# Layer norms, position add and state recurrence of a 512-token network rearranged

**Profile.** The page is one execution under the profiler, slowest core; times in us unless marked ns, Lnnn a source line. Parts: engine busy times, 40 slices in busy tenths (PEclk is TensorE's granted clock), DMA queues, the critical chain, the costliest instruction groups (busy, mean ns, idle before and its releaser), DMA issues.

```text
span 2864.0 us, 35211 instructions
## 1 busy us (share of the span) xinstructions
PE 2705.4 (94%) x12840; PEld 2252.6 (79%) x12840; DVE 1474.2 (51%) x2214; ACT 913.8 (32%) x1445; POOL 968.8 (34%) x623
## 2 busy tenths in 40 slices
PE   7999999899999999999999899999999999779998
PEld 6878787587888777888787798878888978577787
DVE  5555545655656545344545476443334565834443
ACT  3222224444312124222224565342222232133222
POOL 1978754003679514323524010450000321210310
PEclk9999999988999999899999999899999786759999
DMA  6344445002534462334432210363332245324231
GB/s 173 96 132 138 127 119 156 15 19 59 153 111 139 132 141 81 110 113 129 148 91 77 80 44 1 109 164 97 98 98 84 94 121 123 134 70 121 67 96 59
DMA packets 435041, 295.07 MB, mean 103 GB/s; under 512 B 28947, under 2 KB 414794, under 8 KB 431466
## 3 DMA queue, kind: packets, MB, share of 16 engines
q1 hardware_dynamic: 416810, 212.38, 26.3%
q0 software_dynamic: 18112, 81.08, 9.7%
HBM read 274.07 MB, written 22.50 MB: 104 GB/s over the span
## 4 chain that ended last, share of the span: by engine, by line
PE 75%; DVE 9%; issue 5%; ACT 4%; POOL 4%; DMA 3%; DVEq 0%; SPq 0%; ACTq 0%; POOLq 0%
PE ps L725 54%; PE ps L741 3%; PE ps L889 2%; DVE wl L1882 2%; PE ps L828 2%; ACT wh L1407 2%; PE ps L1314 1%; PE ps L1358 1%; PE ps L1010 1%; PE ps L880 1%; DVE NS L2490 1%; PE ps L898 1%; PE ps L1210 1%; PE ps L834 1%; PE ps L1187 1%
## 5 line engine op out<-in xcount | busy, mean ns | idle before, releaser
L1882 DVE TENSOR_TENSOR wl<-raw,wh 128x1024 fp32r<-128x1024 f32 x370 | 612.9, 1657 | 1015.3 <-ACT wh L1407 1012.2
L1407 ACT ACTIVATE wh<-raw 128x1024 fp32r<-128x1024 f32 x385 | 407.8, 1059 | 1384.4 <-PE ps L725 1293.1
L725 PE MATMUL ps<-XH,wh 128*128 128x512 f32 x1872 | 738.6, 395 | 15.1 <-DVE wl L1882 15.1
L725 PE MATMUL ps<-XH,wl 128*128 128x512 f32 x1872 | 731.8, 391 | 0.0
L725 PE MATMUL ps<-XL,wh 128*128 128x512 f32 x1872 | 731.6, 391 | 0.0
L725 PEld LDWEIGHTS ps<-XH,wh 128*128 128x128 f32 x1872 | 352.9, 189 | 99.7 <-DVE wl L1882 22.4
L725 PEld LDWEIGHTS ps<-XH,wl 128*128 128x128 f32 x1872 | 353.0, 189 | 74.2 <-issue 1.9
L725 PEld LDWEIGHTS ps<-XL,wh 128*128 128x128 f32 x1872 | 353.0, 189 | 73.7
L725 PE MATMUL ps<-HH,wh 128*128 128x512 f32 x704 | 281.5, 400 | 9.1 <-DVE HL L1901 8.6
L725 PE MATMUL ps<-HL,wh 128*128 128x512 f32 x704 | 277.9, 395 | 0.0
L725 PE MATMUL ps<-HH,wl 128*128 128x512 f32 x704 | 277.6, 394 | 0.0
(11 more groups left out here) (452 smaller groups left out, 3856.6 us busy)
## 6 DMA issues: line engine op xcount, KB each, us to landing
raw<-in_ffn_w_gu SPq DMA_DIRECT2D x176, 512.0 KB, 3.9
raw<-in_ffn_w_down SPq DMA_DIRECT2D x64, 512.0 KB, 4.1
AW<-in_ada_w POOLq DMA_DIRECT2D x24, 1024.0 KB, 7.2
raw<-in_ffn_w_down SPq DMA_DIRECT2D x32, 384.0 KB, 3.5
BS<-s_b POOLq DMA_DIRECT2D x12, 1024.0 KB, 5.2
raw<-in_odd_w_in SPq DMA_DIRECT2D x24, 512.0 KB, 3.7
raw<-in_even_w_in SPq DMA_DIRECT2D x22, 512.0 KB, 4.1
raw<-in_w_out SPq DMA_DIRECT2D x16, 512.0 KB, 4.7
```

What stands on the lines that cost most here:

```text
L725: mm = pe.matmul(ps[:, p % 4, 0:n], w[:, p % 2, k * P:(k + 1) * P], x[:, k, 0:n], start=(k == 0 and a == 0), stop=(k == nk - 1 and a == 2))
L1407: act.activation(wh[:, p % 2, :], raw[:, p % 4, :], ACT.Copy).then_inc(w_hi, 1)
L1882: dve.tensor_tensor(wl[:, p % 2, :], raw[:, p % 4, :], wh[:, p % 2, :].bitcast(F32), ALU.subtract).then_inc(w_lo, 1)
```

**Old kernel.**

| what | value |
|---|---|
| median of 3 runs | 2850.06 us (2845.78 to 2853.98) |
| profiled execution's own time | 2866.02 us |
| span of the profile | 2864.0 us |
| TensorE matmul busy | 2705.4 us (94%) |
| TensorE weight load busy | 2252.6 us (79%) |
| VectorE busy | 1474.2 us (51%) |
| ScalarE busy | 913.8 us (32%) |
| GpSimd busy | 968.8 us (34%) |
| chain that ended last | PE 75%, DVE 9%, issue 5%, ACT 4%, POOL 4%, DMA 3% |

**Task.**

```python
def layer_norm(x, g, b):
    mu = jnp.mean(xf, -1, keepdims=True)
    var = jnp.mean(jnp.square(xf - mu), -1, keepdims=True)
    return ((xf - mu) * lax.rsqrt(var + LN_EPS) * g + b).astype(x.dtype)
...
        x = layer_norm(DN_ALPHA * x + mix, ln_g[layer, 1], ln_b[layer, 1])
        x = layer_norm(DN_ALPHA * x + 0.5 * swiglu(x, ffn_w_gu[layer, 1], ffn_w_down[layer, 1]),
                       ln_g[layer, 2], ln_b[layer, 2])
...
def rmsnorm(x, g):
    y = xf * lax.rsqrt(jnp.mean(xf * xf, axis=-1, keepdims=True) + EPS)
    return (y * g.astype(jnp.float32)).astype(x.dtype)
...
    xl = x + sincos_2d(n_tok, x.shape[-1]).astype(x.dtype)[None]
...
def _linear_recurrence(e1, e2):
    a1, b1 = e1
    a2, b2 = e2
    return a2 * a1, a2 * b1 + b2
```

**Modification.**

- Token sums: the product with the ones is turned round (32 columns of ones stationary, the data moving), so that the sums of each block of 128 tokens lie along the free axis on 32 partitions of their own. MEAN, VAR, ROOT and RSTD become 128x128 tiles (128x4 before). The spread multiplies by a column of the identity.
- The sum of ACC is taken inside the last down-projection panel (running_sum), the mean is spread by itself before the reciprocal root is known, and VectorE subtracts the mean before it scales.
- The early shift of the ffn stages comes behind the second panel (SHIFT_AT 1, before 2), and `down` adds its panel before it makes the next low part of the weights.
- At ffn3's end the affine step goes from VectorE to ScalarE (scale) and GpSimd (adding SCT); ScalarE squares for the even norm in between; the context products come behind both spreads, each half of one with a matmul `keep_warm` whose result is not used.
- The recurrence's states are laid out chunk first, and each step is done as two chains of half the groups, six instructions instead of three. All gelu calls come behind the last state copies.

```diff
-        NEGSQ, VAR, ROOT, RSTD, SHIFTED, SPARE = (ST[:, 4 * i:4 * i + 4] for i in range(6))
+        SPARE = ST[:, 0:1]
+        MEAN, NEGSQ, VAR, ROOT = (NS[:, 2, i * P:(i + 1) * P] for i in range(4))
+        RSTD = NS[:, 4, 0:P]
+        QUARTERS = tuple(slice(32 * b, 32 * b + 32) for b in range(TT))
...
-            H = pb("H", [P, 2, S5G, NCL + 1])
-            UT = H[:].rearrange("p r g c -> p (r g c)")[:, 0:6 * T].rearrange("p (j t c) -> p j t c", j=6, t=L)
+            H = pb("H", [P, NCL + 1, 2, S5G])
...
-        SHIFT_AT = {"ffn0": 2, "wo0": 2, "ffn1": 2, "ffn2": 2, "wo1": 3, "ffn3": 2}
+        SHIFT_AT = {"ffn0": 1, "wo0": 2, "ffn1": 1, "ffn2": 1, "wo1": 3, "ffn3": 1}
...
+                    if within is not None and k == nk - 1:
+                        within()
...
-                    panel(stage, j, 0, hi, lo, nk)
+                    panel(stage, j, 0, hi, lo, nk, within=(lambda: running_sum(stage)) if stage in SHIFT_AT and j == KD - 1 else None)
...
-                    mm = pe.matmul(ps[:, bank, b:b + 1], src[:, b * P:(b + 1) * P], ONES[:, 0:1], start=first and b == 0, stop=last and b == TT - 1)
+                    mm = pe.matmul(ps[QUARTERS[b], bank, 0:P], ONES[:, 0:32], src[:, b * P:(b + 1) * P], start=first, stop=last)
                 return mm
 
             def spread(bank, src):
 
                 for b in range(TT):
-                    mm = pe.matmul(ps[:, bank, b * P:(b + 1) * P], src[:, b:b + 1].broadcast_to([P, P]), IDENT[:], start=True, stop=True)
-                return mm
+                    mm = pe.matmul(ps[:, bank, b * P:(b + 1) * P], IDENT[:, 32 * b:32 * b + 1].broadcast_to([P, P]), src, start=True, stop=True)
+                mm.then_inc(ln_spread, 1)
+
+            def running_sum(stage):
+
+                pe.wait_ge(ln_acc, 7 * LN_NO[stage] + 7)
+                token_means(5, ACC[:], True, False)
 
             def norm(stage, beside=nothing):
 
                 no, last = LN_NO[stage], COUNT[stage] - 1
-                pe.wait_ge(ln_acc, 7 * no + 7)
-                token_means(5, ACC[:], True, False)
...
+                pe.wait_ge(ln_s, no + 1)
+                spread(S_BANK.get(stage, 7), MEAN)
                 pe.wait_ge(rstd_ready, ROOT_NO[stage])
-                spread(4, RSTD).then_inc(ln_spread, 1)
-                pe.wait_ge(ln_s, no + 1)
-                spread(S_BANK.get(stage, 7), SHIFTED).then_inc(ln_spread, 1)
+                spread(4, RSTD)
...
+            def keep_warm():
+
+                pe.matmul(ps[:, (BASE["even"] + 3) % 4, :], HH[:, 0, 0:P], HH[:, 1, :], start=True, stop=True)
...
+                    keep_warm()
...
-                for t in ((0,), (1,))[k]:
+                for t in ((), (0, 1))[k]:
...
-            for t in range(2, S5T):
-                context_b(t)
-                for d in range(2 * (t - 2), 2 * (t - 2) + 2):
-                    rms_square("even", d)
+            for d in range(KD):
+                if d in (2, 4):
+                    context_b(1 + d // 2)
+                rms_square("even", d)
+            context_b(4)
             rms_root("even")
+            context_b(5)
...
-                for d in range(KD if split else 0):
+                for d in range(KD):
                     act.wait_ge(ln_n, 8 * no + d + 1)
+                    if not split:
+                        act.activation(XT[:, d, :], XT[:, d, :], ACT.Identity, scale=COL[:, c0 + d:c0 + d + 1]).then_inc(ln_hi, 1)
+                        beside(("hi", d))
+                        continue
...
+                if isinstance(at, tuple) and at[1] > 0:
+                    even_square(at[1] - 1)
+                for t in {("hi", 2): (0,), ("hi", 4): (1,), ("hi", 6): (2,)}.get(at, ()):
                     context_states(t)
 
+            def even_square(d):
+
+                q = LN_SQ["even"] + d
+                act.wait_ge(ln_aff, 8 * LN_NO["ffn3"] + d + 1)
+                if d == 0:
+                    act.wait_ge(sq_added, 7 * 6)
+                square(q, XT[:, d, :], (sq_used, PE_SQ["even"] + max(d - 1, 0)))
...
-                if t >= 2:
-                    gelu(t - 2)
+                if t == 4:
+                    act.wait_ge(ss_dve, S5T)
+                    act.wait_ge(ss_act, S5T)
+                for j in range(2 * (t - 4), 2 * (t - 4) + 2) if t >= 4 else ():
+                    gelu(j)
...
-                if j < KD - 1:
-                    rest(p + 2)
                 x = XT[:, j, :]
                 dve.wait_ge(pe_panel, p + 1)
...
+                if j < KD - 1:
+                    rest(p + 2)
                 if j == first:
                     dve.wait_ge(ln_mean, 2 * LN_NO[stage] + 1)
                     for d in range(first + 1):
                         dve.wait_ge(*taken_at(stage, at - j + d))
                         dve.tensor_tensor(XT[:, d, :], XT[:, d, :], ps[:, 4, :], ALU.subtract).then_inc(ln_c, 1)
-                for d in ((first + 1,), (first + 2, first + 3), (first + 4, first + 5))[j - first] if 0 <= j - first < 3 else ():
+                for d in {first: (first + 1,), first + 1: (first + 2, first + 3), first + 2: (first + 4, first + 5), first + 3: (first + 6,)}.get(j, ()):
...
+                dve.tensor_copy(MEAN, ps[:, 5, 0:P]).then_inc(ln_s, 1)
+                dve.wait_ge(ln_s, no + 1)
+                dve.scalar_tensor_tensor(NEGSQ, MEAN, -1.0, MEAN, ALU.mult, ALU.mult).then_inc(ln_u, 1)
                 dve.wait_ge(sq_used, PE_SQ[stage] + 1)
-                dve.wait_ge(ln_u, 10 * no + 2)
-                dve.scalar_tensor_tensor(VAR, ps[:, 4, 0:TT], eps, NEGSQ, ALU.add, ALU.add).then_inc(ln_var, 1)
+                dve.wait_ge(ln_u, 9 * no + 1)
+                dve.scalar_tensor_tensor(VAR, ps[:, 4, 0:P], eps, NEGSQ, ALU.add, ALU.add).then_inc(ln_var, 1)
                 reciprocal()
-                dve.tensor_tensor(SHIFTED, SPARE, RSTD, ALU.mult).then_inc(ln_s, 1)
                 bank = S_BANK.get(stage, 7)
 
+                def moved(d):
+                    dve.tensor_tensor(XT[:, d, :], XT[:, d, :], ps[:, bank, :], ALU.subtract).then_inc(ln_u, 1)
+
                 def scaled(d):
-                    dve.tensor_tensor(XT[:, d, :], XT[:, d, :], ps[:, 4, :], ALU.mult).then_inc(ln_u, 1)
-
-                def moved(d):
-                    dve.wait_ge(ln_u, 10 * no + d + 3)
-                    dve.tensor_tensor(XT[:, d, :], XT[:, d, :], ps[:, bank, :], ALU.subtract).then_inc(ln_n, 1)
-
-                def affine(d):
-                    dve.wait_ge(ln_n, 8 * no + d + 1)
-                    dve.wait_ge(sct_ready, d + 1)
-                    dve.scalar_tensor_tensor(XT[:, d, :], XT[:, d, :], COL[:, c0 + d:c0 + d + 1], SCT[:, d, :], ALU.mult, ALU.add).then_inc(ln_aff, 1)
+                    dve.wait_ge(ln_u, 9 * no + d + 2)
+                    dve.tensor_tensor(XT[:, d, :], XT[:, d, :], ps[:, 4, :], ALU.mult).then_inc(ln_n, 1)
                 dve.wait_ge(ln_spread, SPREAD[stage] + 1)
+                moved(0)
+                dve.wait_ge(ln_spread, SPREAD[stage] + 2)
                 scaled(0)
-                dve.wait_ge(ln_spread, SPREAD[stage] + 2)
-                moved(0)
                 for d in range(1, KD + 2):
                     if d < KD:
-                        scaled(d)
+                        moved(d)
                     if 2 <= d <= KD:
-                        moved(d - 1)
-                        if not split:
-                            affine(d - 2)
-                    if not split and d == KD + 1:
-                        affine(d - 2)
+                        scaled(d - 1)
...
-            def advance(states, k, before_first):
-
-                before = states[:, :, :, bass.ds(k - 1, 1)].rearrange("p r g o -> p o r g").broadcast_to([P, 2, 2, S5G])
-                here = states[:, :, :, bass.ds(k, 1)].rearrange("p r g o -> p r (g o)")
-                n = before_first + 3 * k - 3
-                dve.wait_ge(scan, n)
-                dve.tensor_tensor(SCM, L8[:], before, ALU.mult).then_inc(scan, 1)
-                dve.wait_ge(scan, n + 1)
-                dve.tensor_tensor(SCA, SCM[:, 0], SCM[:, 1][:, ::-1], ALU.add).then_inc(scan, 1)
-                dve.wait_ge(scan, n + 2)
-                dve.tensor_tensor(here, here, SCA, ALU.add).then_inc(scan, 1)
+            def advance(states, k, before_first, first=False):
+
+                n = before_first + 6 * k - 6
+                halves = (slice(0, S5G // 2), slice(S5G // 2, S5G))
+                for e, gs in enumerate(halves):
+                    before = states[:, bass.ds(k - 1, 1), :, gs].broadcast_to([P, 2, 2, S5G // 2])
+                    dve.wait_ge(scan, n - (1 - e if not first else 0))
+                    dve.tensor_tensor(SCM[:, :, :, gs], L8[:, :, :, gs], before, ALU.mult).then_inc(scan, 1)
+                for e, gs in enumerate(halves):
+                    dve.wait_ge(scan, n + 1 + e)
+                    dve.tensor_tensor(SCA[:, :, gs], SCM[:, 0, :, gs], SCM[:, 1, ::-1, gs], ALU.add).then_inc(scan, 1)
```

(79 more changed lines are left out.)

**Estimate beforehand.** The prediction took TensorE to bound nearly all of the kernel, the change acting where it waits or runs at the lower clock. Terms of -19 (recurrence), -15 (norms) and -6 us (ffn3's end) summed to -40: 2810 us, range 2785 to 2835.

**Outcome.** New time over old: 0.9859, so faster.

The changed kernel took 2809.56 us (median of 4 runs, 2807.41 to 2820.12) against 2850.37 us (median of 4) before: 40.8 us less, a ratio of 0.9859 with a 95% interval of 0.9843 to 0.9875.

A forecast was written before the change was run, and what follows sets the result against it.

The forecast's parts named there:

- Recurrence, forecast 19: 64 latent steps: from 1.5 to about 1.0 to 1.1 us a step, less 27 to 34 us; term -19 us.
- The cap of 21.5 us of TensorE idling: Latent recurrence: only the 21.5 us TensorE sits idle before its output products can come back.
- the two chains would overlap: Recurrence step: six instructions of 0.2 to 0.3 us, one chain's latency under the other's, about 1.0 to 1.1 us.
- A layer norm, forecast 3 us each less a give-back: Norms: 6 x -3 = -18 us, partly given back by the three RMS norms; term -15 us.
- The stretch from the last add to it: Norm, last tile's add to variance's end, 5.5 us: about 2.5 go with ACC's sum early and GpSimd a panel sooner.
- The 1.0 us that the 128x128 root and reciprocal were to cost: Norms: the 128x128 root and reciprocal were to cost about 1.0 us more.
- The subtraction ahead of the scaling: Norms, first scaling to first high part, 2.4 us: subtracting the mean before the scaling takes off 1.7 us.
- The RMS norms, forecast to give back 3 us: Three RMS norms pay the larger root too, turning the norms' -18 us into -15 us.
- The context stage, forecast 6: Ffn3's end: TensorE bounds the context products at the lower clock, 38.9 us; extra matmuls cost 3 to 6; term -6 us.
- the extra matmuls would raise the clock: Context products: if the twelve extra matmuls raise the clock, about 20 us go; held for less than even.
- The earlier shift: Norms: GpSimd started a panel sooner, counted with ACC's early sum as about 2.5 us.
- The strongest way to the slow side: Recurrence: VectorE overlaps nothing between chains, 1.6 us and more a step; with little norm gain about 2862 us; slower 0.04.

**Why the prediction was right in sum and wrong in its terms.**

The prediction was 2810 us, a gain of 40 us made of 19 for the recurrence, 15 for the norms and 6 for the stage with the context products. The kernel gained 41 us (2850.4 to 2809.6, ratio 0.9859 [0.9843, 0.9875]). The main cause is the shorter layer and RMS norms, 28 of the 31.8 us that the stages outside the recurrence gained in the traces, and not the recurrence: with the recurrence part alone the kernel took 2836.1 us, with everything but the recurrence part 2818.7 us, so the norms and the context stage together are worth 27 to 32 us and the recurrence 9 to 14. The total was met by luck: two misses cancelled, 5 to 10 us too much for the recurrence and 6 to 11 too little for the rest. By stages of the traces the five plain layer norms gave 23.7 us (forecast 15), two RMS norms 4.6 (forecast a loss), and the last feed-forward stage with its context products 3.5 (forecast 9).

- **Recurrence, forecast 19, is 9 to 14: the size was wrong.** The prediction divided the whole stretch by 64 steps, got 1.53 us a step, and set 1.0 to 1.1 us against it. But 12 us of the old 97.7 were six stops of VectorE by GpSimd's 2.4 us instructions, which the change leaves. The steps themselves fell from 5.33 to 4.57 us for four, 12 us over 64 steps, and the stretch from 97.7 to 85.0 us. The cap of 21.5 us of TensorE idling, on which the term was set, was never reached: the idling fell to 10.2 us. That the two chains would overlap was right: pairs of independent 96-element instructions of 0.25 us take 0.43 together. How much the chains, the new layout and the moved gelu calls each gave was not run apart: in the rows, the 192-element product with its strided states took 0.50 us and the two on the new layout take 0.43.
- **A layer norm, forecast 3 us each less a give-back, is 3.4 to 6.0 in the five plain ones.** The step that was mis-sized is the way to the variance. The stretch from the last add to it, forecast to shrink by 2.5 us for ACC's sum taken early and GpSimd started sooner, shrank by 4.0 in the first norm (5.55 to 1.55 us). Of these, 2.9 are TensorE's wait for GpSimd (0.75 us) and the sums of both ACC and ACQ (2.1 us), which no longer stand behind the last add, and 1.1 the cheaper sums of the last tile and its square, which the prediction did not price. Eight sum matmuls took 0.95 to 1.05 us in the old form (1.56 us where the clock fell to 1.2 GHz among them) and 0.43 in the new one, in which they lie on four column positions and start within 0.15 us. No run puts the old form back alone, so this split is read from the rows. The Trainium skill, "TensorE: Matmul & The Clock Gate", section "Part 3: Packing small matmuls — row/col tiling", says that matmuls at different tile positions run at the same time in the array; the trace agrees, with eight of 272 to 297 ns in 0.43 us.
- **Root and spreads: the cost came, and something returned it.** The 1.0 us that the 128x128 root and reciprocal were to cost is real (the reciprocal takes 0.95 us, before 0.18), but the spreads won it back: 8 matmuls in 1.16 us and no longer some 2, at a granted clock of 1.00 where it was 0.50 (the lower level, 1.2 GHz). Before, TensorE had stood idle 1.5 us and run only sums when the clock fell at 456.1 us, among the last of them; now it stands for less than 1 us at a time on the way to the spreads, and the clock holds until behind them. Over all norms, the median of the 120 spread matmuls fell from 421 to 275 ns. That this is the clock is seen in the rows; that the shorter waits keep it up fits them and was run only with the mean (next point). The subtraction ahead of the scaling gave 1.7 us, as forecast.
- **The mean spread by itself** was priced only as that subtraction. With the mean spread behind the root the kernel took 2817.7 us, 8 us more, a difference that four executions do not resolve; its trace shows 1.0 to 2.7 us more in each of four norms. Part of it is the clock: TensorE idled 1.9 us before the spreads, and the sixteen matmuls then took 3.30 us at a granted clock of 0.59, not 2 x 1.16 at 1.00.
- **The RMS norms, forecast to give back 3 us, gained over 4**: 2.1 us in the odd layer's and 2.5 in the last. They pay the larger root, and something returns more than that; the cheaper sums and the spread at the higher clock are the likely reasons, but no run tests them there. The sign of this step was wrong.
- **The context stage, forecast 6 from context work beyond its norm's 3, gained less than the 9**: 3.5 us up to the first even product, and about 6 with the first pair of even panels taken in (from the last panel to that pair's end 83.5 us before, 77.6 after). The prediction held it for less likely than not that the extra matmuls would raise the clock, and they did not: it falls to 1.2 GHz 5 to 6 us into the context products with and without them, and without them the kernel took 2801.3 us, 8 us less, of which 4 are seen in this stage and the rest is within the spread of the times. What the prediction did not look for is the new wait: moving the position adds to GpSimd put the loads of the context tiles behind eight adds, and TensorE stood 9.3 us for them. With two loads issued between the adds the kernel took 2795.0 us and the stage was 9.3 us shorter. So 9.3 of the 15.2 us that this stage could gain (83.5 to 68.3 us with the early loads) went into a wait that the change itself made.
- **The earlier shift** was counted as GpSimd starting a panel sooner. With the shift a panel later TensorE stalls 1.5 us in each of four norms waiting for GpSimd's sum, but the time was 2812.4 us, 3 us more, which the runs do not resolve. Its share is between 0 and 6 us. Behind the second attention output asking early gained nothing: TensorE stands there 4.6 us for GpSimd's sum in both kernels, now inside the last panel.
- **The strongest way to the slow side**, no overlap between the chains and 1.6 us a step, did not come: the average step is 1.14 us outside the stalls. The strided copies did get slower (ScalarE's copy of the states 1.05 to 1.94 us), and from the last instruction of the recurrence to the first output product it is now 2.1 us and not 1.2.

One caution on the two profiles: their spans differ by 55 us, 14 more than the medians. A run of 128 small matmuls in the compression stage took 14.4 us in five traces and 25.8 to 26.2 in three, with old and new norms in both groups, at a granted clock of 1.00 or about 0.5. It is not a gain of the change.

**What to carry to other kernels.**

Before dividing a stretch by its steps, take out the instructions that another engine stopped: they stay when the steps get shorter. For a few sums over partitions at the end of a chain, put the data on the moving side and the blocks on column positions of their own, and let TensorE do whatever is ready (here the mean) while the rest of the chain runs. When work moves to an engine that also issues loads, look at which transfers now stand behind it.

**What the hardware showed that was not expected.**

- Column positions: eight float32 sum matmuls on four positions took 0.43 us; eight on the full width with one moving column each took 0.95 to 1.05 us at the same full clock, behind weight loads of 0.19 us that start 0.11 us apart.
- The clock of a stretch of small matmuls can differ where its own code does not: 128 matmuls of 62 columns behind dense panels took 14.4 us at a granted clock of 1.00 in five kernels and 25.8 to 26.2 us at about 0.5 in three.
- Matmuls put in to keep the clock at 2.4 GHz did not: it fell to 1.2 GHz at 2219.3 us of the trace with them and at 2219.5 without, 5 to 6 us into the context products.
- A larger free axis cost VectorE little in most of a norm's steps: copies and multiply-adds of 128x128 took 0.29 us against 0.16 for 128x4. The reciprocal is the exception, 0.95 against 0.18.
